# Other places in the order for norms, q copies and pooling products, and one tile's reverse scores kept on chip

### What is the reference?

```python
u = rms_norm(x, norm_in_g)                       # x: (4, 4096, 1024)
pool_x, pool_z, m_x, m_z = split(u @ w_in, 4)    # 1024 columns each
y_pool = pool_mixer(pool_x, pool_w, pool_scale) * silu(pool_z)   # windows 2/4/8/16
c = silu(centred_depthwise_conv(m_x, conv_w, conv_b))            # width 5
q, k, v = headwise(c, w_q), headwise(c, w_k), headwise(m_x, w_v) # 4x4 blocks
h = mlstm(q, k, v) + flip(mlstm(flip(q), flip(k), flip(v)))      # 4 heads, chunks of 128
y_m = (head_norm(h) * mh_norm_w + skip_w * c) * silu(m_z)
out = rms_norm(x + concat(y_pool, y_m) @ w_out, norm_out_g)
```

### Which lines change?

Input norms, their statistics, warming products and transposes of the first tiles get another order. The q copies of even column blocks go from DVE to ACT. The steps after the last forward scores are interleaved with two `px` steps, which with other pooling steps were part of the first reverse tiles. `SR` of tiles 29 and 30 goes to buffers of its own that share the space of `JUNK`; that of tile 30 is no longer stored to DRAM and loaded back. The output norm of tile T+1 (with its store and the load of tile T-2) is placed behind the second output sum of tile T. Several steps of the last tiles get other places, and the bulk steps are dealt out by a running total.

```diff
     out = []
     for x in tiles:
         turn = [("xT", x), ("uTd" if x % 2 else "uTa", x)] if x < N_TPE else [("xtr", x)]
-        out.append((1.0, ([("xstat", 5), ("xstat", 6)] if x == 5 else []) + [("xn", x)] + ([("xstat", x + 2)] if x < 3 else []) + ([("xdma", x + 3)] if 5 <= x + 3 < 32 else [])))
+        out.append((1.0, [("xn", x)] + ([("xstat", x + 2)] if x < 3 else []) + ([("xdma", x + 3)] if 5 <= x + 3 < 32 else [])))
         ahead = [("xstat", x + 2)] if 5 <= x < 30 else []
         out.append((1.0, turn + ahead + ([("utst", x // 4)] if x % 4 == 3 and x >= 15 else [])))
     return out
...
     out = [(0.0, [("edge", 0)] if b == 0 else [("halo", b)] + ([("edge", 7)] if b == 7 else []))]
     if b == 0:
         for cc in range(8):
-            out.append((2.0, ([("cd", cc)] if cc >= 2 else []) + [("mx", 0, cc), ("mxh", cc)]))
+            out.append((2.0, ([("cd", cc)] if cc >= 2 else []) + [("mx", 0, cc), ("mxh", cc)] + ([("xstat", 4 + cc)] if cc in (1, 2) else [])))
             if cc >= 1:
                 out.append((1.1, [("conv", 0, cc - 1)]))
         out.append((1.1, [("conv", 0, 7)]))
...
     return out
+def turned(steps):
+    parts = [[("px", 28, 0)], [("px", 28, 1)], [("ldu", 13), ("band", 15, 2), ("band", 15, 3), ("mz", 14, 0)]]
+    i = steps.index(("B", 0, 31, 0))
+    j = steps.index(("B", 0, 31, 1))
+    return steps[:i] + parts[0] + steps[i:j] + parts[1] + steps[j:] + parts[2]
 def fa_list(T):
     return [(2.5, [("bn", T)]), (2.0, [("rs", T)]), (0.5, [("nm", T)]), (2.5, [("hn", T)]), (2.8, [("sct", T)]),
             (1.5, [("hT", T), ("ymt", T)]), (5.0, [("ym", T)])]
 def fb_list(T):
-    return [(3.5, [("wo", T, 0), ("oo", T, 0)]), (4.5, [("wo", T, 1), ("oo", T, 1)]), (1.5, [("osq", T)]), (1.0, [("os", T)]),
-            (1.0, [("outt", T), ("outst", T)])]
+    return [(3.5, [("wo", T, 0), ("oo", T, 0)]), (4.5, [("wo", T, 1), ("oo", T, 1)] + (out_list(T + 1) if T < 31 else [])),
+            (1.5, [("osq", T)]), (1.0, [("os", T)]), (1.0, [])]
+def out_list(T):
+    return [("outt", T), ("outst", T)] + ([("ldx", T - 3)] if T >= 19 else [])
 def last_tiles(bulk):
     pieces = [s for _, e in bulk for s in e]
     assert sorted(pieces) == sorted([("px", 15, i) for i in range(2)] + [(n, 8, j) for n in ("pz", "band") for j in range(4)]), pieces
-    placed = [(0.0, [("ldx", 17), ("ldh", 16), ("ldct", 16)])]
-    for T, at in ((17, (0.1, 1.2, 2.8, 4.6, 5.8, 7.2, 8.4)), (16, (9.2, 10.0, 10.3, 11.8, 12.6, 13.0, 14.0))):
-        placed += [(t, e) for t, (_, e) in zip(at, scan_list(1, T))]
-    for T, at in ((18, (0.0, 0.2, 2.6, 2.7, 3.0, 6.3, 8.6)), (17, (9.0, 10.9, 13.4, 13.5, 14.0, 16.0, 18.2)),
+    placed = [(0.0, [("ldh", 16), ("ldct", 16)])]
+    placed += [(0.1, [("B", 1, 17, 0)]), (1.2, [("dn", 1, 17, 0), ("U", 1, 17, 0), ("X", 1, 17, 0)]), (2.2, [("ho", 17, 0), ("ho", 17, 1), ("cb", 1, 17, 0)]),
+               (2.8, [("U", 1, 17, 1), ("X", 1, 17, 1)]), (4.6, [("cb", 1, 17, 1)]), (5.2, [("B", 1, 17, 1)]),
+               (5.8, [("dn", 1, 17, 1), ("ho", 17, 2), ("ho", 17, 3), ("U", 1, 17, 2), ("X", 1, 17, 2), ("cb", 1, 17, 2)]),
+               (7.2, [("U", 1, 17, 3), ("X", 1, 17, 3)]), (8.4, [("cb", 1, 17, 3)])]
+    placed += [(t, e) for t, (_, e) in zip((9.2, 10.0, 10.1, 11.8, 12.6, 13.0, 14.0), scan_list(1, 16))]
+    for T, at in ((18, (0.0, 0.2, 2.3, 2.4, 3.0, 6.3, 8.6)), (17, (10.2, 10.9, 13.4, 13.5, 14.0, 17.0, 18.2)),
                   (16, (14.6, 16.8, 18.4, 18.5, 19.0, 21.5, 24.5))):
         placed += [(t, e) for t, (_, e) in zip(at, fa_list(T))]
     for T, at in ((19, (2.0, 7.0, 10.5, 12.2, 14.0)), (18, (19.5, 23.0, 27.0, 27.2, 29.0)), (17, (26.8, 30.4, 34.2, 34.4, 36.5))):
-        placed += [(t, e) for t, (_, e) in zip(at, fb_list(T))]
-    placed += [(14.1, [("ldx", 16)])]
+        placed += [(t, [s for s in e if s not in out_list(19)]) for t, (_, e) in zip(at, fb_list(T))]
+    placed += [(15.0, out_list(19))]
+    placed += [(36.6, out_list(17))]
     placed += [(t, [("px", 15, i)]) for i, t in enumerate((0.3, 5.0))]
     placed += [(t, [("pz", 8, j)]) for j, t in enumerate((10.3, 12.0, 14.2, 16.5))]
     placed += [(t, [("band", 8, j)]) for j, t in enumerate((13.6, 16.0, 18.3, 18.8))]
...
     steps = [("xdma", x) for x in range(3)] + [("wmx", 0), ("xdma", 3), ("xdma", 4)] + [("wmx", j) for j in range(1, 4)]
     steps += [("gdiag",), ("cd", 0), ("cd", 1), ("xstat", 0), ("grow", 0), ("grow", 1)]
     steps += [s for f in folds[:5] for s in f] + [("xstat", 1), ("fold", 0)]
-    for x in range(5):
-        steps += [s for _, e in x_list([x]) for s in e]
-        steps += {0: [("wca", 0), ("fold", 1), ("fold", 2)], 1: [s for f in folds[5:] for s in f] + [("fold", 3)], 2: [("fold", 4)]}.get(x, [])
-        steps += [("warm", x)] if x >= 1 else []
+    steps += [("xn", 0), ("xstat", 2), ("xT", 0), ("xn", 1), ("uTa", 0), ("wca", 0), ("fold", 1), ("fold", 2)]
+    steps += [("xT", 1), ("xn", 2), ("xdma", 5), ("uTd", 1), ("xstat", 3), ("xstat", 4)] + [s for f in folds[5:] for s in f] + [("fold", 3)]
+    steps += [("xT", 2), ("xn", 3), ("xdma", 6), ("uTa", 2), ("fold", 4)]
+    steps += [("xT", 3), ("xn", 4), ("xdma", 7), ("uTd", 3)] + [("warm", 3)] + [("xT", 4), ("uTa", 4)] + [("warm", 4)]
     steps += [("wcd", 1), ("wcp", 2), ("wcp", 3)]
     for b in range(5):
         tiles = x_list([x for x in range(4 * b + 5, 4 * b + 9) if x < 32])
-        tiles = [(6.0, [])] + tiles + [(0.5, [])] if b == 0 else tiles + [(1.5, [])]
+        tiles = [(5.0, [])] + tiles + [(0.8, [])] if b == 0 else tiles + [(1.5, [])]
         steps += merged(a_list(b), b_list(b - 1) if b > 0 else [], tiles, fold_lists(b))
     bulk = []
     for p in range(13, 6, -1):
         bulk += bulk_list(p)
-    steps += scan_blocks()
-    share = sum(w for w, _ in bulk) / 14
+    steps += turned(scan_blocks())
+    first, bulk = bulk[:2], bulk[2:]
+    given = 0.0
+    share = (sum(w for w, _ in bulk) - 11.9) / 12
     steps = paced(steps, (("px", 8), ("pz", 8), ("mz", 8), ("out", len(WO_ROWS))))
     for T in range(31, 16, -1):
         steps += {29: [("ldx", 31), ("ldx", 30)], 28: [("ldx", 29)]}.get(T, []) + ([("ldc", T - 1)] if T <= 28 else []) + [("ldqv", T - 1)]
         if T == 17:
             return steps + last_tiles(bulk)
-        if 16 <= T <= 28:
-            steps += [("ldx", T)]
         if T == 30:
             steps += [("ldh", 29)]
         if 17 <= T <= 29:
             steps += [("ldh", T - 1)]
         if 17 <= T <= 30:
             steps += [("ldct", T - 1)]
-        part, w = [], 0.0
+        part = []
         if T >= 30:
-            part = bulk_list(14)[8:14] if T == 31 else bulk_list(14)[14:]
-        while T < 30 and bulk and (w + bulk[0][0] / 2 <= share * 1.001 or T == 16):
+            part = bulk_list(14)[14:16] if T == 31 else bulk_list(14)[16:] + first
+        while T < 30 and len(bulk) > 10 and given + bulk[0][0] / 2 <= (30 - T) * share * 1.001:
             part.append(bulk.pop(0))
-            w += part[-1][0]
+            given += part[-1][0]
         steps += merged(scan_list(1, T) + ([(6.0, [])] if T <= 17 else []), fa_list(T + 1) if T < 31 else [], fb_list(T + 2) if 16 < T < 30 else [], part)
...
 def mm_drain(st):
     kind = st[0]
     return {"grow": ("act", "grow"), "cT": ("act", "cTa") if kind == "cT" and st[1] % 2 else ("dve", "cTd"), "xT": ("dve", "uTd") if kind == "xT" and st[1] % 2 else ("act", "uTa"), "mx": ("act", "mx"),
-            "conv": ("act", "conv"), "q": ("dve", "q"), "gate": ("dve", "gb1"), "gc": ("act", "gx"), "vt": ("dve", "vt") if kind == "vt" and st[1] < 16 else ("act", "vr"), "S": ("dve", "SR"), "px": ("act", "px"),
+            "conv": ("act", "conv"), "q": ("dve", "qd") if kind == "q" and st[2] % 2 else ("act", "qa"), "gate": ("dve", "gb1"), "gc": ("act", "gx"), "vt": ("dve", "vt") if kind == "vt" and st[1] < 16 else ("act", "vr"), "S": ("dve", "SR"), "px": ("act", "px"),
             "pz": ("act", "pz"), "mz": ("act", "mz"), "band": ("dve", "band"), "hT": ("dve", "ymt"), "wo": ("dve", "oo"),
             "aq": ("dve", "aqev"), "pfold": ("act", "pfold")}.get(kind)
...
     k.CS = [fresh(f"cs{h}", [128, 2, 257], F32) for h in range(4)]
     k.ST = [fresh(f"st{i}", [128, 4, 128], BF16) for i in range(2)]
     k.SR = fresh("sr", [128, 4, 128], BF16)
-    k.JUNK = fresh("junk", [128, D], BF16)
+    o_junk = area(2048)
+    k.JUNK = sb("junk", [128, D], BF16, o_junk)
+    k.SRJ = [sb(f"srj{i}", [128, 4, 128], BF16, o_junk + i * 1024) for i in range(2)]
     o_cb, o_hf = area(4 * 2 * 1056), area(12352)
     k.CB = [[sb(f"cb{i}_{h}", [128, 2, 257], BF16, o_cb + (i * 4 + h) * 1056) for h in range(4)] for i in range(2)]
...
                         in_=k.CTB[b % 2][:, :, :, :]).then_inc(s[f"cst{b % 2}"], 16)
         elif kind == "qst":
             b = a[0]
-            sp.after("dve", "q", b, 7)
+            q_copied(sp, b)
             e.dma_start(out=k.Q_s[b - 4, :, :].rearrange("p (t c q) -> p t c q", c=8, q=128),
```

(62 more changed lines are left out.)

### What did one profiled run look like?

One profiled execution on the slowest core, in us unless ns is written; L12 is line 12 of the kernel. 1 busy time (PEld: TensorE's weight loads), 2 busy tenths in 40 slices (PEclk: granted clock), 3 DMA queues, 4 the chain that ended last, 5 costly groups with the idle time before them and its releaser, 6 DMA issues.

```text
span 780.6 us, 16339 instructions; the slowest of 8 cores (771.4 to 780.6 us)
## 1 busy us (share of the span) xinstructions
PE 689.3 (88%) x5276; PEld 431.7 (55%) x5276; DVE 423.8 (54%) x875; ACT 375.8 (48%) x652; POOL 271.0 (35%) x337
## 2 busy tenths in 40 slices
PE   5889999998898798988876889999999999999686
PEld 4445555664555454554564555666666555666352
DVE  4332545242556757657564746554556556555663
ACT  5256555764657567465562433434443444344231
POOL 4434221212115254064342134432433344433462
PEclk9999999999999999999998999999999999999899
DMA  8625976994956926859785553756576654556512
GB/s 245 222 78 112 221 136 122 120 160 107 174 176 163 250 71 175 190 128 155 219 143 111 132 116 84 167 125 160 117 169 143 145 136 99 148 127 131 137 55 81
DMA packets 86322, 112.20 MB, mean 144 GB/s; under 512 B 45456, under 2 KB 59280, under 8 KB 84704
## 3 DMA queue, kind: packets, MB, share of 16 engines
q1 hardware_dynamic: 80272, 100.40, 52.9%
q0 software_dynamic: 5968, 10.76, 11.4%
HBM read 77.16 MB, written 34.88 MB: 144 GB/s over the span
## 4 chain that ended last, share of the span: by engine, by line
PE 50%; DVE 17%; issue 14%; DMA 8%; POOL 6%; ACT 3%; DVEq 1%; SPq 1%; POOLq 0%; ACTq 0%
PE ps_mm L1483 13%; PE ps_mm L1694 8%; PE ps_mm L1651 6%; PE ps_mm L1499 5%; DMA SR_s<-sb_sr 4%; POOL sb_tt L947 4%; DVE sb_bs L1364 3%; DMA sb_ut<-sb_xn 3%; PE ps_mm L1639 2%; PE ps_bb L1590 2%; DVE sb_cs L1344 2%; PE ps_pd L1603 2%; DVE sb_tt L1384 2%; DVE sb_xn L1201 1%; PE ps_bb L1587 1%
## 5 line engine op out<-in xcount | busy, mean ns | idle before, releaser
L1483 PE MATMUL ps_mm<-sb_ut,sb_w_mx 128*128 128x512 bf16 (+1 forms) x512 | 122.4, 387 | 3.1 <-DMA sb_ut<-sb_xn 3.0
L1344 DVE SCALAR_TENSOR_TENSOR sb_cs<-sb_cs,sb_gd,ps_pd 128x514 f32<-128x514 f32 x112 | 83.7, 748 | 30.3 <-PE ps_pd L1603 26.3
L1109 ACT ACTIVATE sb_cb<-sb_cs,sb_gd 128x514 bf16<-128x514 f32 x120 | 85.3, 717 | 19.3 <-DVE sb_cs L1344 18.2
L1499 PE MATMUL ps_mm<-sb_mxt,sb_cd 128*128 128x512 bf16 x320 | 79.4, 382 | 8.4 <-DVE sb_sr L1315 6.1
L1483 PEld LDWEIGHTS ps_mm<-sb_ut,sb_w_mx 128*128 128x128 bf16 x512 | 49.9, 100 | 58.8 <-issue 9.7
L1054 ACT ACTIVATE sb_mxt<-ps_mm 128x512 bf16<-128x512 f32 (+1 forms) x64 | 37.8, 595 | 75.6 <-PE ps_mm L1483 75.3
L1124 ACT ACTIVATE sb_px<-ps_mm 128x512 bf16<-128x512 f32 x34 | 20.3, 597 | 108.9 <-PE ps_mm L1639 108.9
L1694 PE MATMUL ps_mm<-sb_w_out,sb_ym 128*128 128x512 bf16 x256 | 60.4, 379 | 3.9 <-POOL sb_ym L955 3.5
L1639 PE MATMUL ps_mm<-sb_w_px,sb_utp 128*128 128x512 bf16 x240 | 59.5, 393 | 4.3 <-DVE sb_oo L1404 3.2
L1694 PE MATMUL ps_mm<-sb_w_out,sb_ypt 128*128 128x512 bf16 x256 | 60.5, 379 | 0.0
L1065 ACT ACTIVATE sb_ctb<-ps_mm,sb_sm 128x512 bf16<-128x512 f32 x64 | 43.4, 687 | 35.2 <-PE ps_mm L1499 34.9
(11 more groups left out here) (178 smaller groups left out, 1340.3 us busy)
## 6 DMA issues: line engine op xcount, KB each, us to landing
sb_xt<-xl SPq DMA_DIRECT2D x32, 512.0 KB, 6.3
sb_oo<-xl SPq DMA_DIRECT2D x16, 512.0 KB, 8.9
out<-sb_oo SPq DMA_DIRECT2D x15, 512.0 KB, 3.1
HF_s<-sb_hf SPq DMA_DIRECT2D x14, 512.0 KB, 8.0
sb_hf<-HF_s SPq DMA_DIRECT2D x14, 512.0 KB, 7.9
VAR_s<-sb_var SPq DMA_DIRECT2D x16, 257.0 KB, 3.1
sb_wst<-w_mx SPq DMA_DIRECT2D x4, 1024.0 KB, 17.5
UT_s<-sb_ut SPq DMA_DIRECT2D x8, 512.0 KB, 5.2
```

What stands on the lines that cost most here:

```text
L1109: e.activation(out=k.CB[T % 2][h][:, :, :], in_=k.CS[h][:, :, :], func=AF.Copy, scale=k.GD[:, T - 16, 4 * d + h:4 * d + h + 1]).then_inc(s ...
L1344: op = e.scalar_tensor_tensor(out=k.CS[h][:, :, :], in0=k.CS[h][:, :, :], scalar=scale, in1=k.PD[:, :, 0:257], op0=ALU.mult, op1=ALU.add)
L1483: op = e.matmul(ps[:, 0:n], lhsT=k.WMX[:, cc // 2, kc, (cc % 2) * 128:(cc % 2 + 1) * 128], rhs=k.UT[b % 2][:, kc, 2:2 + n], start=(kc == 0 ...
L1499: op = e.matmul(ps[:], lhsT=k.CD[:, cc * 5 + j, :], rhs=k.MXT[b % 2][:, cc, j:j + 512], start=(j == 0), stop=(j == 4))
```

### How long did it take before?

| what | before |
|---|---|
| time, median of 3 runs | 778.02 us (777.02 to 784.93) |
| profiled execution: its time / the slowest core's span | 781.71 us / 780.6 us |
| the other cores' spans | 771.4 to 778.4 us |
| PE busy | 689.3 us (88%) |
| DVE / ACT / POOL busy | 423.8 / 375.8 / 271.0 us |
| PE busy, 0 to 35 us | 23.87 us, granted clock 0.95 |
| PE busy, 35 to 60 us | 22.39 of 25 us, clock 0.93 |
| PE busy, 220 to 320 us | 86.81 of 100 us, clock 0.97; ACT 61.97, DVE 65.93 |
| PE busy, 345 to 410 us | 53.91 of 65 us |
| PE busy, 410 to 440 us | 21.82 of 30 us, clock 0.83 |
| PE busy, 480 to 715 us | 224.12 of 235 us, clock 1.00 |
| PE busy, 715 to 757 us | 31.83 of 42 us |
| DVE waits for POOL's output norm factor (L978), 480 to 725 us | 42.9 us in 11 waits |

### Did it help?

New time over old: 0.9636, so faster.

| | before | after |
|---|---|---|
| time, median of the runs | 780.69 us (777.02 to 784.93, 4 runs) | 754.15 us (748.9 to 845.77, 4 runs) |
| profiled execution, time / slowest core's span | 781.71 / 780.6 us | 748.9 / 747.9 us |
| PE busy | 689.3 us (88%) | 675.3 us (90%) |
| DVE / ACT / POOL busy | 423.8 / 375.8 / 271.0 us | 407.1 / 382.4 / 270.7 us |

The ratio is 0.9636 with a 95% interval from 0.9524 to 0.9748: the kernel is faster by 3.6%. One of the four runs after (845.77 us) had a die at a lower clock; runs like it are in no ratio and in no median of the experiments, and without it the median after is 749.76 us.

What follows compares the result with a forecast made beforehand. PE was taken to bound the kernel, busy 689 of 780.6 us. Terms of 4 + 1.5 + 1.5 + 5 + 3 = 15 us were cut to 12, giving 766 us, with a range from 758 to 775 us.

Steps and rivals of the forecast that it cites:

- Output norm: Reverse scan: moving the norm behind the next sum returns half of PE's 10.2 us lost to VectorE, taken as 3 us.
- The ceiling: Whole kernel: the change can only win back the 91 us in which PE idles or runs at the low clock.
- Start: First tiles: 4 us from earlier norms, statistics and fewer warming products, plus 1.5 us of idle time near 47 us.
- q copies: Scan blocks: half of the q copies leave VectorE for ScalarE, which has room; 1.5 us.
- Join: Between the two scans: tile 30's store wait of 2.70 us goes, pooling products fill two gaps; 5 us with the clock.
- Last tiles: End of the reverse scan: the same work gets new places, counted as nothing.
- The deduction: Whole sum: 15 us cut to 12 us because gains at one place are partly swallowed by the next wait.
- the other side: q copies on ScalarE hold up evictions, later output norm delays x loads: about 786 us; over 1% slower 0.04.

### Why was the prediction right in direction and wrong in size?

The forecast was 766 us, 12 less than the 778 us of before, with a range from 758 to 775 us. The kernel takes 754.15 us by the median of all runs, and 749.76 us by that of the three in the ratio. The direction and the mechanism at the start and in the reverse scan held, but the sum of 15 us was half of the 31.1 us that the profiled executions differ by (about 28 us by the medians over all executions).

**The main cause.** Two parts make the kernel faster. The output norm in the reverse scan was moved behind the next tile's sum: with this alone undone, the kernel takes 760.32 us and its profiled execution, by the median of its cores, loses 8.8 of the 31.1 us. The order of norms, statistics and transposes at the start, with two sets of warming products dropped: with this alone undone it takes 761.50 us and loses 8.9 us. With only these two parts on top of the kernel before, 23.6 of the 31.1 us are there (759.56 us).

**Output norm, forecast 3 us, measured 8.8: the step that failed most.** The forecast said that VectorE stands for GpSimd's factor and makes PE lose 7.0 us on state updates and 3.2 on output sums, which is right: after the change both rows are gone from PE's waits, and VectorE's 42.9 us of waiting for the factor too. It then halved the 10.2 us, as PE's order would hide part, and took 3. Nothing was hidden: twelve tiles take 254.1 us after and 264.8 with only the norm put back, and PE's order is the same in both. PE's waits for state updates account for 9.0 of these 10.7 us; the rest lies in slightly longer busy time and stays unexplained. Of the 10.2 us that were counted, 7.8 lie in these tiles. The other 2.4 are one wait at the norm of tile 20, just behind them, and it had company that was not counted: PE then waited another 2.8 us, and a px step behind took 3.6 us at the low clock instead of 1.9. There another 6.1 us are won even with the last tiles in their old order; 2.0 to 4.6 us are given back further on.

**The ceiling.** The forecast said that the change can only win back the 91 us in which PE idles or runs at the low clock. Work at the low clock is no part of these 91 us but of PE's 689 us of busy time, and that fell too, by 14.0 us, of which the eight dropped products are 3.7 us at most. So about 10 us of the gain came from a share that the forecast held to be fixed.

**Start, forecast 4 + 1.5 us, measured 8.9.** The places were right, and so was the size up to the first projection product, which starts 4.6 us earlier where 4 were forecast. What failed is the other term, 1.5 us for the idle time near 47 us: between there and the next block PE took 4.3 us less for the same 218 products. The wait for tile 5's norm alone was 2.6 us, and the low clock behind it, on five of the eight cores, had stretched PE's work by another 1.7. The dropped warming products are worth only 1.9 us; with them put back alone the lead at block 1 is 7.0 us instead of 8.9. The order is worth the rest.

**q copies, forecast 1.5 us, measured 1.2 at the end.** By tile 26's scores they are worth 3.7 us, which is near what this stretch scatters by. Most of it is taken back at tile 28, whose reverse scores wait for a store of tile 27's (13.92 us long): PE stands there for 4.0 us with the copies shared and 1.0 without (medians of the cores). With only the copies put back the kernel takes 751.78 us, 2.0 more than the changed one and within the spread of its runs.

**Join, forecast 5 us, measured 2.4.** The fill of the two gaps of 1.9 us works as forecast, and with it the clock there: with the join alone put back it reads 0.76 from 410 to 431 us, with the change 1.00. But the wait of 2.70 us for tile 30's reverse scores, credited to the store that is gone, was that of one core. On the seven others it was 1.0 us before, and it is 1.0 us with and without the new buffers. And the filled gaps paid only in part: taking the px and mz steps out of the reverse scan let PE idle 8.8 us there, where it idles 5.1 us with them in place.

**Last tiles, forecast nothing, measured 2.4 us.** The row of places was taken for a reshuffle of equal worth. With the old places the stretch behind tile 18's transpose takes 52.5 instead of 50.5 us.

**The deduction.** From 15 to 12 us, since gains would be swallowed by the next wait. At two of five places they were (q copies, join). At the start not at all, as its 8.9 us are still there in full at the end, and of what the norm wins in the reverse scan only 2 to 5 us are given back.

**What the other side was built on** did not come: PE waited 0.9 us for a q copy by ScalarE, as it had for one by VectorE, its waits for ScalarE's conv results stayed at 3.2 us (before 2.8), and in the reverse scan neither PE nor VectorE shows a wait for a load of x.

**What stays open.** The five parts undone one at a time lose 8.9 + 8.8 + 2.4 + 1.2 + 2.4 = 23.7 us. The other 7.4 us belong to no part alone. About 3 of them are the long execution that the lead was measured from (777.7 us for the median core, where 774.7 is usual). Part of the rest is the overlap just ahead of the last tiles, where the lead grows by 6.6 us: undoing the norm costs 2.7 of them and undoing the last tiles 0.5, since each covers for the other. What the remainder is, no run tells. The losses of 1.2 and 2.4 us at the end are each one execution against one, and the three executions of the changed kernel itself differ by 8 us. The join's and the last tiles' are borne out by the stretches in which they arise, which repeat within 1 us; that of the q copies is not.

### What carries over to other kernels?

Where one list sets the order of all engines, look for an instruction on a busy helper engine that waits for a number from a third engine, and count what stands behind it: here 42.9 us of waiting on VectorE cost PE over 10 of 264 us, and one step moved behind the next thing that was ready gave them back. If the profile names the wait of the bounding engine and the change takes away what released it late, take the whole sum of those waits as the gain and not half, and add the work that ran at the low clock after them: here 7.8 us of such waits stood in twelve tiles, which took 10.9 us less (264.1 to 253.2) with the same work once the norm had moved. Discount where a wait that runs on its own time, like that for a store of 13.92 us, stands next. Look for each wait on every core before you count it: the 2.70 us of one core were 1.0 us on seven others. Products moved into a gap are worth what they leave behind: if the place that they left then idles, they have brought only the difference.

### What did the runs show of the hardware?

The granted clock gave as much as some waits. In each trace it has two levels, full and half. On some cores the records of the clock begin only after 23 us, so the means of the cores and the first row below (1.00) leave out a stretch of about 14 us at half clock that the other cores show between 12 and 30 us. Over the cores with full records, half clock sums to 46 us before (five cores) and 27 us after (four cores). As work at half clock takes nearly twice as long (1.89 and 3.57 us for a px step), that is worth an estimated 10 us, and with the eight dropped products (3.7 us at most) it comes near the 14.0 us by which PE is less busy. By stage, the windows of the kernel after show where the clock still falls; the columns are the window, its length, busy us with instruction counts of PE, PEld, DVE, ACT and POOL, granted clock, DMA share and GB/s:

```profile
0.00:56.60 56.60, 46.78 (x308) 28.87 (x309) 25.23 (x49) 31.75 (x58) 28.15 (x41) 1.00 0.65 199
...
338.00:428.00 90.00, 72.60 (x643) 51.04 (x640) 53.79 (x125) 45.61 (x77) 29.76 (x34) 0.96 0.79 157
428.00:682.00 254.00, 244.97 (x1829) 163.03 (x1827) 143.74 (x350) 106.67 (x191) 96.93 (x82) 1.00 0.55 140
682.00:748.00 66.00, 52.00 (x348) 31.39 (x345) 37.69 (x77) 20.85 (x39) 31.46 (x29) 0.96 0.32 96
```

Before, the same four stages had 0.95, 0.93, 1.00 and 0.92. After, the clock falls around the wait of 3.80 us for tile 28's scores and around one of 3.78 us near 708 us, and it is full through the reverse scan, where PE is busy 96% of the time. But it also fell near 207 us on this core, where the longest listed wait just before was 0.87 us. The Trainium skill, in the page "TensorE: Matmul & The Clock Gate", section "What's actually happening", says that a gate sets the array's clock by how busy PE has recently been, with two states of 1.2 and 2.4 GHz. The trace agrees: the records hold full and half clock only, and a px step took 1.89 us at the one level and 3.57 at the other.

The same transfer varies by a factor: the 512 KB load of x for the output sum took a median of 8.9 us to land before and 3.9 us after, and one store of reverse scores, 128 KB, took 13.92 us in a stretch in which the DMA engines moved 232 GB/s. The wait on that store is a place where arriving earlier brought little, since PE's median wait there was 1.0 us with the q copies put back and 4.0 us without.
